# Squares of a norm added in pairs on VectorE before the ones-matmul

### What is the reference?

```python
def rms_norm(x, g):
    xf = x.astype(jnp.float32)
    y = xf * lax.rsqrt(jnp.mean(xf * xf, axis=-1, keepdims=True) + RMS_EPS)
    return (y * g.astype(jnp.float32)).astype(x.dtype)

def hybrid_layer(...):
    h = rms_norm(x, g_mix)
    z = h @ w_in                      # q, k, v of 16 heads and 3 gate blocks
    ...                               # dilated window, block-sparse and memory attention
    y = (gates[:, :, 0] * (o_a @ w_pa) + gates[:, :, 1] * (o_b @ w_pb)
         + gates[:, :, 2] * (o_m @ w_pm))
    x = x + y @ w_o
    hm = rms_norm(x, g_mlp)
    x = x + jnp.square(jax.nn.relu(hm @ w_up)) @ w_down
    return x
```

### What does the change do?

With `paired`, VectorE adds two neighbouring squares in bf16 into the buffer of the second, and the ones-matmul runs on the sum: four matmuls in place of eight. Two squares are joined in the step behind the second of them, and the ones-matmul of the sum comes in the step after. The norm takes one step more. The buffer of the first square is free after the sum, that of the second after the matmul. Paired are all norms before the MLP, both memory norms, and of the norms at the end of each layer those of token tiles 0 and 1.

```diff
-    def norm_gen(src, l, tt, n, gidx, ver, at, over=(), final=False, to="G", off=0):
+    def norm_gen(src, l, tt, n, gidx, ver, at, over=(), final=False, to="G", off=0, paired=False):
...
+        def join(c):
+
+            a, o = sqs[c - 1], sqs[c]
+            j = add("sqadd", n=n, a=a["slot"], b=o["slot"], of=(a["id"], o["id"]))
+            left["nq"][a["slot"]] = (("sqsum", j["id"]),)
+            return j
+
+        def pair_stat(c, j):
+            s = add("stat", first=c == 1, last=c == 7, n=n, bank=b, bfree=bfree, sq=sqs[c]["slot"], of=("sqsum", j["id"]))
+            left["nq"][sqs[c]["slot"]] = (("stat", s["id"]),)
+            return s
+
+        joined = None
         for c in range(8):
-            if c >= 3:
+            if paired:
+                if c >= 2 and c % 2 == 0:
+                    joined = join(c - 1)
+                elif c >= 3:
+                    pair_stat(c - 2, joined)
+            elif c >= 3:
                 stat(c - 3)
             si, free = ring["nq"].take()
             sqs.append(add("sqr", src=src, l=l, c=c, tt=tt, n=n, off=off, slot=si, free=free, at=at(c)))
             yield
-        stat(5)
-        stat(6)
-        s = stat(7)
+        if paired:
+            joined = join(7)
+            yield
+            s = pair_stat(7, joined)
+        else:
+            stat(5)
+            stat(6)
+            s = stat(7)
...
-            for _ in norm_gen("mem", l, 0, 256, l * 3 + 1, (l, "mem"), lambda c: ("memload", l), to="P"):
+            for _ in norm_gen("mem", l, 0, 256, l * 3 + 1, (l, "mem"), lambda c: ("memload", l), to="P", paired=True):
...
-                bgq.append((tt, norm_gen("x", l, tt, 512, l * 3 + 2, hm, lambda c, tt=tt, at=dict(xat): at[(c, tt)], over=(last["gate"],))))
+                bgq.append((tt, norm_gen("x", l, tt, 512, l * 3 + 2, hm, lambda c, tt=tt, at=dict(xat): at[(c, tt)], over=(last["gate"],), paired=True)))
...
-                    bgq.append(("mem", norm_gen("mem", l + 1, 0, 256, (l + 1) * 3 + 1, (l + 1, "mem"), lambda c: ("memload", l + 1))))
+                    bgq.append(("mem", norm_gen("mem", l + 1, 0, 256, (l + 1) * 3 + 1, (l + 1, "mem"), lambda c: ("memload", l + 1), paired=True)))
...
-                        bgq.append((tt, norm_gen("x", l + 1, tt, 512, (l + 1) * 3, (l + 1, "x", 0), lambda c, tt=tt, at=at: at[(c, tt)], over=(("up", uids[3]),))))
+                        bgq.append((tt, norm_gen("x", l + 1, tt, 512, (l + 1) * 3, (l + 1, "x", 0), lambda c, tt=tt, at=at: at[(c, tt)], over=(("up", uids[3]),), paired=tt < 2)))
                     elif tt < 3:
-                        bgq.append((tt, norm_gen("x", l, tt, 512, 0, None, lambda c, tt=tt, at=at: at[(c, tt)], final=True)))
+                        bgq.append((tt, norm_gen("x", l, tt, 512, 0, None, lambda c, tt=tt, at=at: at[(c, tt)], final=True, paired=tt < 2)))
...
-                if k == "hmul":
+                if k == "sqadd":
+                    a, o = sqn[s["a"]][:, 0:s["n"]], sqn[s["b"]][:, 0:s["n"]]
+                    w.wait_ge("sqr", s["of"][0])
+                    w.wait_ge("sqr", s["of"][1])
+                    e.tensor_tensor(out=o, in0=a, in1=o, op=ALU.add).then_inc(sem["sqsum"], C.up("sqsum", i))
+                elif k == "hmul":
```

More of the change, by code:

```diff
@@ L274, in stat @@
         def stat(c):
-            s = add("stat", c=c, n=n, bank=b, bfree=bfree, sq=sqs[c]["slot"], of=sqs[c]["id"])
+            s = add("stat", first=c == 0, last=c == 7, n=n, bank=b, bfree=bfree, sq=sqs[c]["slot"], of=("sqr", sqs[c]["id"]))
             left["nq"][sqs[c]["slot"]] = (("stat", s["id"]),)
             return s
-        for c in range(8):
-            if c >= 3:
+        def join(c):
[8 more added lines that the diff above has]
+        joined = None
+        for c in range(8):
+            if paired:
[4 more added lines that the diff above has]
+            elif c >= 3:
                 stat(c - 3)
@@ L851 @@
 ACT_SEMS = ("warm", "sqr", "ln", "rstd", "mk0", "mvt", "sqcp", "vt", "exp", "aln", "aexp", "qa", "qm0", "sig", "relu", "ocp")
-DVE_SEMS = ( "h", "mk1", "cosm", "sinm", "qk1", "acc", "fin", "afin", "kmr", "kmb", "gsb", "top", "pick", "qm1", "prod", "x", "outmul", "frec")
+DVE_SEMS = ("sqsum", "h", "mk1", "cosm", "sinm", "qk1", "acc", "fin", "afin", "kmr", "kmb", "gsb", "top", "pick", "qm1", "prod", "x", "outmul", "frec")
 POOL_SEMS = ("eps", "ropefill", "own0", "own", "ones0", "kmb0", "vmones", "bt0", "vones", "qk0", "y1", "y", "u")
@@ L945, in pe_program @@
                 if k == "stat":
-                    w.wait_ge("sqr", s["of"])
-                    if s["c"] == 0:
+                    w.wait_ge(*s["of"])
+                    if s["first"]:
                         w.all_of(s["bfree"])
                     e.matmul(banks[s["bank"]][:, 0:s["n"]], lhsT=ones, rhs=sqn[s["sq"]][:, 0:s["n"]],
-                             start=s["c"] == 0, stop=s["c"] == 7).then_inc(sem["stat"], C.up("stat", i))
+                             start=s["first"], stop=s["last"]).then_inc(sem["stat"], C.up("stat", i))
                 elif k == "mk":
```

### What did one profiled run look like?

The page is one execution under the profiler, slowest core; times in us unless marked ns, Lnnn a source line. Parts: engine busy times, 40 slices in busy tenths (PEclk is TensorE's granted clock), DMA queues, the critical chain, the costliest instruction groups (busy, mean ns, idle before and its releaser), DMA issues.

```text
span 2154.2 us, 38579 instructions; the slowest of 8 cores (2147.8 to 2154.2 us)
## 1 busy us (share of the span) xinstructions
PE 2048.0 (95%) x12788; PEld 1033.8 (48%) x12788; DVE 1007.2 (47%) x1648; ACT 868.2 (40%) x1584; POOL 666.3 (31%) x587
## 2 busy tenths in 40 slices
PE   4889999999999999999978999999999999999997
PEld 1456665444444444444435566644444444444443
DVE  4644366434445433333565535643443544444337
ACT  4578865424323111111346797652242311111123
POOL 2312232533422333333223213334243333333331
PEclk9899999999999999999999999999999999999998
DMA  9110015544432222222231100175343222222214
GB/s 222 31 31 17 17 20 138 130 76 74 75 81 40 40 40 40 40 40 40 94 99 31 31 17 17 32 197 106 68 76 73 40 40 40 40 40 40 40 20 157
DMA packets 21789, 133.95 MB, mean 62 GB/s; under 512 B 2504, under 2 KB 4680, under 8 KB 14352
## 3 DMA queue, kind: packets, MB, share of 16 engines
q0 software_dynamic: 12816, 85.99, 22.6%
q1 hardware_dynamic: 8784, 45.50, 6.4%
HBM read 200.68 MB, written 16.78 MB: 101 GB/s over the span
## 4 chain that ended last, share of the span: by engine, by line
PE 80%; DVE 6%; issue 5%; POOL 3%; ACT 3%; DMA 1%; SPq 1%; DVEq 0%; ACTq 0%; POOLq 0%
PE ps L1138 20%; PE ps L1147 19%; PE ps L1109 15%; PE ps L1129 5%; PE ps L1120 4%; PE ps L974 3%; PE ps L1046 3%; PE ps L1003 3%; PE ps L1087 2%; DVE tmpB L1265 2%; POOL xT_sb L1399 2%; POOL set L1399 2%; DMA xT_sb<-xT 1%; PE ps L949 1%; PE ps L985 1%
## 5 line engine op out<-in xcount | busy, mean ns | idle before, releaser
L1354 DVE TENSOR_TENSOR xT_sb<-ps,xT_sb 128x512 f32<-128x512 f32 (+1 forms) x584 | 397.9, 683 | 521.9 <-PE ps L1147 395.1
L1147 PE MATMUL ps<-oT,wr 128*128 128x512 bf16 (+1 forms) x2080 | 462.3, 377 | 13.2 <-DVE xT_sb L1354 13.2
L1416 POOL TENSOR_TENSOR oT<-oT 128x512 bf16<-128x512 bf16 x256 | 270.6, 1057 | 630.4 <-ACT oT L1228 630.1
L1138 PE MATMUL ps<-hT,wr 128*128 128x512 bf16 x2048 | 455.1, 379 | 1.3 <-DVE hT L1241 1.3
L1228 ACT ACTIVATE oT<-ps 128x512 bf16<-128x512 f32 x256 | 152.8, 597 | 660.8 <-PE ps L1138 654.9
L1209 ACT ACTIVATE xT_sb<-ps 128x512 bf16<-128x512 f32 (+1 forms) x624 | 326.9, 547 | 153.8 <-PE ps L1046 40.6
L1109 PE MATMUL ps<-hT,wr 128*128 128x512 bf16 x1536 | 363.1, 379 | 0.5 <-ACT xT_sb L1189 0.4
L1147 PEld LDWEIGHTS ps<-oT,wr 128*128 128x128 bf16 x2080 | 202.3, 98 | 258.7 <-issue 26.9
L1138 PEld LDWEIGHTS ps<-hT,wr 128*128 128x128 bf16 x2048 | 200.3, 98 | 241.9 <-issue 2.2
L1109 PEld LDWEIGHTS ps<-hT,wr 128*128 128x128 bf16 x1536 | 149.7, 98 | 180.5 <-issue 2.9
L974 PE MATMUL ps<-hT,wr 128*128 128x512 bf16 x768 | 219.2, 391 | 4.9 <-DMA wr<-wstream 3.5
(11 more groups left out here) (109 smaller groups left out, 1935.0 us busy)
## 6 DMA issues: line engine op xcount, KB each, us to landing
wr<-wstream POOLq DMA_DIRECT2D x42, 1024.0 KB, 8.0
wr<-wstream POOLq DMA_DIRECT2D x32, 960.0 KB, 7.9
wr<-wstream POOLq DMA_DIRECT2D x11, 768.0 KB, 7.0
xT_sb<-xT SPq DMA_DIRECT2D x16, 512.0 KB, 20.6
xT_sb<-xT SPq DMA_DIRECT2D x4, 2048.0 KB, 16.7
xspill<-xT_sb SPq DMA_DIRECT2D x4, 2048.0 KB, 7.0
xT_sb<-xspill SPq DMA_DIRECT2D x4, 2048.0 KB, 15.6
outT<-xT_sb SPq DMA_DIRECT2D x12, 512.0 KB, 2.6
```

The costliest lines, as they stand in the source:

```text
L1138: m = e.matmul(banks[s["bank"]][:, :], lhsT=wU[:, kc, s["j"] * 128:(s["j"] + 1) * 128], rhs=hT[:, kc, s["tt"] * 512:(s["tt"] + 1) * 512], ...
L1147: m = e.matmul(banks[s["bank"]][:, 0:s["n"]], lhsT=wD[:, jj, s["co"] * 128:(s["co"] + 1) * 128], rhs=uT[s["ui"]][:, jj, s["off"]:s["off"] ...
L1354: e.tensor_tensor(out=dst, in0=banks[s["bank"]][:, 0:n], in1=dst, op=ALU.add).then_inc(sem["x"], C.up("x", i))
L1416: e.tensor_tensor(out=uT[s["ui"]][:, s["j"], :], in0=r, in1=r, op=ALU.mult).then_inc(sem["u"], C.up("u", i))
```

### How long did it take before?

| | |
|---|---|
| time, median of 3 runs | 2157.45 us (2155.59 to 2158.04) |
| the profiled execution | 2155.78 us, span of its slowest core 2154.2 us |
| TensorE matmul busy | 2048.0 us (95%) |
| VectorE busy | 1007.2 us (47%) |
| ScalarE busy | 868.2 us (40%) |
| GpSimd busy | 666.3 us (31%) |
| chain that ended last | TensorE 80%, VectorE 6%, issue 5% |

### Faster or slower?

Run time went up by 1.1%.

The changed kernel takes 2180.37 us (median) against 2157.37 us for the kernel before in the same series: ratio 1.0107, 95% interval 1.0095 to 1.0119. It is 23 us slower; 2162 us was forecast.

A forecast was written before the change was run, and what follows sets the result against it. TensorE was taken to bound the touched stages. Layer ends +12 us, norms between mixer and MLP -6.9, down-group crossings +2 and memory norms -0.8 gave +6, shaded to +5: 2162 us, range 2153 to 2171.

The forecast's parts named there:

- TensorE sets the time, and each ones-matmul dropped saves 0.22 us: In the touched stages TensorE has no gap; dropping 48 ones-matmuls of 512 columns and 8 of 256 saves 11.2 us.
- The last down groups go from a cycle of 1.3 us to one of 2.5 us: At a layer's end, group, addition to x, sum and ones-matmul run in order: 2.5 us against 1.3 us, three times.
- 12 us net for both layer ends: Waits in the last down groups and the norm before them: about 6 us per layer, net of these norms' savings.
- 4.5 us: Last down groups of a layer: three longer cycles and about 0.9 us for the last pair, +4.5 us net.
- the norm ahead of them: Before the last down groups, the third square waits behind a relu; reciprocal root and VectorE's end come 1.5 us later.
- The other ten norms keep 7.7 us less 2 us: Eight norms between mixer and MLP save 6.9 us, memory norms 0.8 us, less about 1 us per layer.
- less about 1 us per layer where the fourth norm crosses a down group: Of the norms between mixer and MLP, the fourth crosses a down group, costing about 1 us per layer.
- the memory norm as a gain: The two memory norms, of 256 columns, were to save 0.8 us together.
- The way to the other side: Last down groups: VectorE's multiplications bound them, so most of 11.2 us stays, 2150 us; faster by over 0.2% had 0.24.

### Why the direction was right and the size wrong

The change makes the kernel 23 us slower (2180.4 against 2157.4 us); 5 us slower was forecast, 2162 us. The main cause: at the end of each layer TensorE waits for pair sums that stand behind an addition to x on VectorE, and its clock falls behind some of these waits. The two layer ends make 19.9 of the 22 us by which the median core is longer: 12.5 us of waits and 7.4 us of clock. With only the four norms there paired the kernel is just as slow, ratio 1.0107; with the same instructions and one norm step moved ahead of each of token tile 2's last down groups, 14 us come back (ratio 1.0042, 2168.4 us).

The direction was right for the reason given, the waits at the layer ends. Two steps failed: the clock was left out (item 3), and the ten other norms were to save 5.7 us where they cost 2.7 us (item 4).

1. *TensorE sets the time, and each ones-matmul dropped saves 0.22 us.* Right where nothing waits: the stretch with three norms beside mixer and first up groups is 2.8 us shorter in layer 0 (3 x 4 x 0.216 = 2.6 us), and in layer 1 the mixer is 2.2 us shorter.

2. *The last down groups go from a cycle of 1.3 us to one of 2.5 us.* Right: the trace has 2.59 us, with the sum at 0.42 us where 0.4 us was taken. All waits together were forecast at 12 us net for both layer ends. With zero matmuls in these waits, which leave the cycle at 2.58 us and only hold the clock, the ends were 5.9 and 6.6 us longer than before: 12.5 us. The closeness is in part luck: in the last down groups the waits come to 5.4 us per layer where 4.5 us was forecast, and the norm ahead of them to 1.0 us where 1.5 us was.

3. *The missed term: the clock.* The sum priced every matmul at the full clock. In the changed kernel TensorE was busy for 4.8 of 9.4 us in those groups, and then, at layer 0's end, the granted clock was 0.50 for about 9 us (1.2 GHz in place of 2.4 GHz); 12 matmuls took 5.33 us, where with the clock at 1.00 they take 2.75 us. At layer 1's end the clock held behind the same waits in five of six cores and was lost further ahead, beside the norm before them (22.9 to 23.2 us at a mean of 0.93, where it is 21.5 us with zero matmuls). Without zero matmuls the two ends were 10.3 and 9.6 us longer, 19.9 us in place of 12.5 us, so the clock is 7.4 us there. At the start of the MLP, where no zero matmul stood, the cores themselves show the price: in the changed kernel's layer 1 four of six cores had 3.4 us at the lower clock and took 55.6 us for the first eighth of the MLP (before: 52.6 us), the two without it 53.9 us, 1.7 us less. In layer 0 all six had it in the stretch behind the fourth norm (17.9 to 18.2 us, before 14.6 us); with the zero matmuls further on only one of six had (18.2 us), and the others took 16.5 us. In all the kernel with zero matmuls took 2171.2 us, 9 us less than the change (10 us by the ratios). Why the starts of the MLP kept their clock there is not shown, as no zero matmul stands in them. The Trainium skill, page "TensorE: Matmul & The Clock Gate", section "Wait — 56ns, not 53.3ns?", has matmuls of 512 columns start every 427 ns at the lower level and every 216 ns at the upper one; the trace agrees, with 0.22 us before and about 0.43 us between the 12 matmuls.

4. *The other ten norms keep 7.7 us less 2 us.* Wrong: with those ten alone paired the kernel took 2160.2 us, ratio 1.0002, so nothing is kept; in the change itself their stretches are 2.7 us longer than before, 8.4 us off the forecast. The step that failed is "less about 1 us per layer where the fourth norm crosses a down group", and the memory norm as a gain. Layer 0 lost 4.7 us there, layer 1 2.1 us: the fourth norm's products come later and the next up group waits for them (0.88, 0.88 and 0.29 us), in the change the clock falls behind that for 3.4 us, and TensorE waits 0.35 to 0.39 us for three of the four sums of layer 1's memory norm, where four dropped matmuls of 256 columns save 0.43 us in all (an estimate, at half of 0.216 us each); the stretch with it is 1.3 us longer.

5. *The way to the other side, that VectorE's multiplications bound those groups anyway and give the wait back.* It did not happen: with the waits moved away the down groups of token tile 2 lose only 0.8 us per layer against before, so VectorE's multiplications would not have hidden the waits. Nor is VectorE's added work the cause: with the sums made into a buffer that nobody reads the kernel took 2160.4 us, ratio 1.0010.

What stays open: with the one step moved ahead the layer ends are still 2.6 and 3.6 us longer than before. Of it 2.3 and 1.1 us lie in the stretch with the norm of token tile 0, whose first two ones-matmuls wait 0.84 and 1.46 us for their sums; in layer 0 the clock also falls behind these two waits in five of six cores (0.93 over the stretch), in layer 1 in one. That norm was not tried alone. And no run shows what decides whether the clock falls behind a wait.

### What carries over to other kernels?

Moving work from the engine that bounds to one that idles adds a hop, and the hop must fit between producer and reader in the order of both engines: here half the ones-matmuls were saved, at 0.22 us each, but a sum behind an addition to x in VectorE's order cost 1.35 us each time. Look at the densest place where the helper's steps are dealt out, not at the average one; moving a step ahead of the group was worth 14 us with the same instructions. And where waits leave TensorE about half idle (here busy in 4.8 of 9.4 us), work the sum out at both levels of the clock: here it fell behind such waits in one layer and held in the other.

### What did the runs show of the hardware?

- The clock can fall without any long gap: in the last down groups of layer 0 no wait was over 1.5 us, each between groups of matmuls, and the granted clock still fell in all six cores, on the slowest to 0.50. In layer 1, with the same waits and TensorE busy in 4.96 of 9.40 us, it stayed at 1.00 in five of six. Matmuls with a zero matrix, 1.08 us of them in each wait, kept it at 1.00 in all.
- In attention a lower clock cost nothing that can be seen. Over the same 80 us the changed kernel had a granted clock of 0.94 in place of 0.98 and started 728 matmuls in place of 738; before and after:

```profile
100.00:180.00 80.00, 73.31 (x738) 44.41 (x736) 39.42 (x86) 60.23 (x125) 15.28 (x12) 0.98 0.12 21
```

```profile
100.00:180.00 80.00, 73.59 (x728) 44.66 (x726) 39.93 (x89) 59.57 (x123) 15.75 (x11) 0.94 0.12 21
```

  The whole stretch up to the first gate group was no longer (349.4 us against 350.3 us, medians of six cores, which lie between 346.9 and 353.3 us before).
